# The end of a mixer stage reordered: recurrent outputs in PSUM banks of their own, stream attention one point earlier, and half of the output product and the residual's turn placed ahead of the products that need y

**Profile.** One profiled execution on the slowest core, in us unless ns is written; L12 is line 12 of the kernel. 1 busy time (PEld: TensorE's weight loads), 2 busy tenths in 40 slices (PEclk: granted clock), 3 DMA queues, 4 the chain that ended last, 5 costly groups with the idle time before them and its releaser, 6 DMA issues.

```text
span 1062.2 us, 17424 instructions; the slowest of 8 cores (1044.0 to 1062.2 us)
## 1 busy us (share of the span) xinstructions
PE 1016.7 (96%) x7518; PEld 818.7 (77%) x7518; DVE 595.5 (56%) x666; ACT 512.7 (48%) x606; POOL 79.1 (7%) x95
## 2 busy tenths in 40 slices
PE   6999999999999989999999998899999999979997
PEld 5888888888888779788777676688777878758875
DVE  4333232323112274666554634479898888768885
ACT  5332322223111353563434433567777776767773
POOL 0000000000000122050304041000000000000000
PEclk9999999999999989999999989699999999999999
DMA  7323223232222324222201056379998999768992
GB/s 218 117 82 118 101 82 117 80 119 80 100 98 80 114 79 148 88 94 82 82 2 52 23 164 236 112 244 334 350 366 299 335 349 370 247 235 266 336 377 86
DMA packets 28091, 182.16 MB, mean 171 GB/s; under 512 B 4151, under 2 KB 4935, under 8 KB 6894
## 3 DMA queue, kind: packets, MB, share of 16 engines
q1 hardware_dynamic: 28014, 181.04, 48.9%
HBM read 179.17 MB, written 1.86 MB: 170 GB/s over the span
## 4 chain that ended last, share of the span: by engine, by line
PE 85%; DVE 7%; ACT 4%; issue 3%; DMA 0%; SPq 0%; DVEq 0%; ACTq 0%
PE ps L537 68%; DVE w_lo L506 3%; ACT w_hi L490 2%; PE ps L1873 2%; PE ps L547 1%; PE ps L1854 1%; PE ps L1864 1%; PE ps L792 1%; PE ps L603 1%; PE ps L778 1%; PE ps L1831 1%; ACT junk L641 1%; PE ps L2451 1%; PE ps L668 1%; PE ps L1432 1%
## 5 line engine op out<-in xcount | busy, mean ns | idle before, releaser
L506 DVE TENSOR_TENSOR w_lo<-raw,w_hi 128x2048 fp32r<-128x2048 f32 (+1 forms) x96 | 197.8, 2073 | 139.1 <-ACT w_hi L490 139.0
L490 ACT ACTIVATE w_hi<-raw 128x2048 fp32r<-128x2048 f32 (+1 forms) x97 | 165.6, 1722 | 183.8 <-PE ps L537 183.2
L537 PE MATMUL ps<-act_hi,w_hi 128*128 128x512 f32 (+2 forms) x504 | 191.6, 380 | 4.4 <-DVE act_lo L682 3.7
L537 PE MATMUL ps<-act_lo,w_hi 128*128 128x512 f32 (+2 forms) x504 | 188.3, 374 | 0.0
L537 PE MATMUL ps<-act_hi,w_lo 128*128 128x512 f32 (+2 forms) x504 | 188.3, 374 | 0.0
L506 DVE TENSOR_TENSOR w_lo<-act_memory,w_hi 128x2048 fp32r<-128x2048 f32 x56 | 126.5, 2287 | 15.0 <-ACT w_hi L490 15.0
L537 PEld LDWEIGHTS ps<-act_hi,w_hi 128*128 128x128 f32 x504 | 96.9, 192 | 22.2 <-issue 5.2
L537 PE MATMUL ps<-w_hi,m_hi 128*128 128x512 f32 x272 | 109.9, 404 | 3.6 <-DVE w_lo L506 3.6
L537 PEld LDWEIGHTS ps<-act_hi,w_lo 128*128 128x128 f32 x504 | 96.8, 192 | 16.3
L537 PEld LDWEIGHTS ps<-act_lo,w_hi 128*128 128x128 f32 x504 | 96.9, 192 | 16.1 <-issue 0.5
L537 PE MATMUL ps<-w_hi,m_lo 128*128 128x512 f32 x272 | 107.0, 393 | 0.0
(11 more groups left out here) (352 smaller groups left out, 1484.5 us busy)
## 6 DMA issues: line engine op xcount, KB each, us to landing
raw<-in_panels SPq DMA_DIRECT2D x87, 1024.0 KB, 6.1
act_memory<-in_panels SPq DMA_DIRECT2D x56, 1024.0 KB, 9.9
x<-in_panels SPq DMA_DIRECT2D x18, 1024.0 KB, 9.6
x<-in_x SPq DMA_DIRECT2D x4, 512.0 KB, 9.1
k_cache<-in_k_cache SPq DMA_DIRECT2D x2, 1024.0 KB, 7.1
v_cache<-in_v_cache SPq DMA_DIRECT2D x2, 1024.0 KB, 8.8
consts<-in_consts SPq DMA_DIRECT2D x1, 928.0 KB, 7.5
g_post<-in_norm_g SPq DMA_DIRECT2D x1, 512.0 KB, 13.3
```

Source lines behind the costliest of these rows:

```text
L490: ins = act.activation(half_of(hi[hi_slot(i)][:, :], half), half_of(raw_slots[raw_slot(i)], half), ACT.Copy)
L506: ins = dve.tensor_tensor(half_of(lo[slot][:, :], half), half_of(raw_slots[raw_slot(i)], half), half_of(hi[slot][:, :], half).bitcast(F32) ...
L537: mm = pe.matmul(out, left[a], right[b], start=(first and n == 0), stop=(last and n == 2))
```

**Old kernel.**

| | before |
|---|---|
| median of 3 runs | 1064.8 us |
| the profiled execution | 1063.97 us, span of its slowest core (core 5) 1062.2 us |
| spans of the 8 cores | 1044.0 to 1062.2 us |
| PE / DVE / ACT busy | 1016.7 / 595.5 / 512.7 us |
| granted TensorE clock, core 5 | 0.979 of full |
| DMA | 182.16 MB, mean 171 GB/s |
| last tile's U, W and KV end | 649.96 us |
| row's turn behind the output product starts (L792) | 694.21 us |
| first product of the next FFN | 696.15 us |

**Computes.**

```python
def macaron_half(x, g_pre, g_post, w_in, w_out):
    return x + FFN_RES_SCALE * rms_norm(swiglu(rms_norm(x, g_pre), w_in, w_out), g_post)

def rwkv7_scan(s0, r, w, k, v, a_, b_):
    def step(s, inp):
        r_t, w_t, k_t, v_t, a_t, b_t = inp
        sa = jnp.einsum('bhij,bhj->bhi', s, a_t)
        s = s * w_t[:, :, None, :] + sa[..., :, None] * b_t[:, :, None, :] + v_t[..., :, None] * k_t[:, :, None, :]
        return s, jnp.einsum('bhij,bhj->bhi', s, r_t)
    ...

# even mixer (layer 0), after the projections; o_fox is softmax attention with forget biases
    s_fin, y = rwkv7_scan(s0, r_h, rh(decay), k_mod, v_h, -kk, kk * rh(a))
    ym = jnp.mean(y, axis=-1, keepdims=True)
    yv = jnp.mean(jnp.square(y - ym), axis=-1, keepdims=True)
    y = ((y - ym) * lax.rsqrt(yv + GN_EPS)).reshape(bsz, t_len, RW_WIDTH)
    y = y * rw_ln_g.astype(f32) + rw_ln_b.astype(f32)
    bonus = jnp.sum(r_h * k_mod * rw_rk.astype(f32), axis=-1, keepdims=True) * v_h
    y = (y + bonus.reshape(bsz, t_len, RW_WIDTH)) * g
    mixed = jnp.concatenate([o_fox.reshape(bsz, t_len, FOX_WIDTH), y.astype(h.dtype)], axis=-1)
    out = mixed @ w_out

# each layer: macaron_half, mixer, x + rms_norm(mixer(rms_norm(x)), ng[3]), macaron_half
# layer 0 has the even mixer, layer 1 a gated MLP mixer
```

**Patch.** The second chunk's and first chunk's outputs of the last tile go to banks 2 and 3 (in place of the back halves of banks 4 and 5, whose front halves hold the state's products), so that YA waits for the u values and not for the state's addition, and BU not for YB. A copy of the state (`out_a`) is gone: the injected state is written to `out_a` and the old one stays where it was. The stream attention starts at point 52 and not 53, its cache sums are made in two parts at 48 and 50, the first output panel's product stands at point 63 with the rounding of the attention output at 61, and the turn of the residual follows the gain spreads, ahead of both panels of y. VectorE forms the gained residual between its two pieces of y. The second half of the panels' prefetch is issued after YA1; one panel goes ahead of the even outputs' stores.

```diff
-    "last": """... tn4 qn4 bonus tn5 qn5 qn6 u0 sadd0 s0 out_a inject_b u1 sadd1 s1 yc0 yg0 yc1 yg1 yn0 y0 yn1 y1 lo0
+    "last": """gk0 gk1 tn2 qn2 bonus ... qn6 u0 sadd0 s0 inject_b u1 yc0 yg0 sadd1 s1 yc1 yg1
...
-        U W KV WS0 YB0 BU0 WS1 YB1 YA0 BU1 mean0 YA1 var0 mean1 var1""".split(),
+        U W KV WS0 YB0 BU0 YA0 WS1 YB1 mean0 YA1 BU1 mean1 var0 var1""".split(),
...
-    put("pe", 52, "cache_sums")
-    put("act", 52, "cache_sums")
+    for n in range(2):
+        put("pe", 48 + 2 * n, "cache_sums", n)
+        put("act", 48 + 2 * n, "cache_sums", n)
     for b in range(NS):
-        at = 53 + 5 * b
+        at = 52 + 5 * b
...
-    split(15, (56, 57), (57, 58))
-    put("act", 64, "fox_hi")
-    put("dve", 64, "fox_lo")
-    split(16, (66, 66), (66, 66))
-    return plan, 67
+    split(15, (53, 54), (54, 55))
+    put("act", 61, "fox_hi")
+    put("dve", 61, "fox_lo")
+    put("pe", 63, "fox_out")
+    return plan, 64
...
     def pe_YA(pe, X, step, c):
         pe.wait_ge(s_rwe, E[f"YB{c}", X])
-        pe.wait_ge(s_rwd, V[f"sadd{c}", X])
+        pe.wait_ge(s_rwa, A[f"u{c}", X])
+        pe.wait_ge(s_rwd, V[f"u{c}", X])
         for src, keys in ((v_tok, gK), (u_tok, gB[X % 2])):
             for j, h, hh in each_head():
-                mm = pe.matmul(ps[part(h), 4 + c, part(4 + j)],
+                mm = pe.matmul(ps[part(h), 2 + c, part(j)],
...
# pe_mixer, last tile
             pe_BU(pe, X, step, 0)
+            if own:
+                pe_YA(pe, X, step, 0)
             pe_beside(pe, point + 13)
             pe_WS(pe, X, step, 1)
             if own:
                 pe_YB(pe, X, step, 1)
-                pe_YA(pe, X, step, 0)
+                pe_mean(pe, step, 0)
             pe_beside(pe, point + 14)
+            if own:
+                pe_YA(pe, X, step, 1)
             pe_BU(pe, X, step, 1)
             pe_beside(pe, point + 15)
-        pe_mean(pe, step, 0)
-        pe_YA(pe, OWN, step, 1)
+        pe_mean(pe, step, 1)
         pe_var(pe, step, 0)
-        pe_mean(pe, step, 1)
         pe.wait_ge(s_rwd, V["sadd1", OWN])
-        pe.wait_ge(s_mlo, 1)
-        pe_mixer_out(pe, "even_out", mixed, ((0, 0, 0),), range(2))
+        pe_mixer_out(pe, "even_out", mixed, ((1, 1, 0),), range(2))
         pe_var(pe, step, 1)
-        pe_mixer_out(pe, "even_out", mixed, ((0, 0, 0),), range(2, 4))
-        pe_mixer_out(pe, "even_out", mixed, ((1, 1, 0),))
+        pe_mixer_out(pe, "even_out", mixed, ((1, 1, 0),), range(2, 4))
...
-        pe_spread(pe, gain_row(0, PRE_GAIN), 6)
+        pe_spread(pe, gain_row(0, POST_GAIN), 0)
+        pe_turn_x(pe, 0)
...
# dve_mixer, behind the last tile
-        dve_y_centred(dve, step, 0)
         dve_y_centred(dve, step, 1)
-        dve_beside(dve, upto, AFTER)
+        upto(EVEN_END + 3, 0)
         dve_y_scaled(dve, step, 0)
+        dve_next_x(dve, 0)
         dve_y_scaled(dve, step, 1)
         dve_y_lo(dve, step, 0)
         dve_y_lo(dve, step, 1)
...
+        upto(EVEN_END + 3, 1)
...
# SyncE, panel loads
         sp_caches(sp, 0)
+        sp_panels(sp, EVEN_END + 5, EVEN_END + 6)
         sp_even_outputs(sp)
         sp_panels(sp, EVEN_END + 2, EVEN_END + 4)
         sp_caches(sp, 1)
-        sp_panels(sp, EVEN_END + 4, EVEN_END + 8)
+        sp_panels(sp, EVEN_END + 4, EVEN_END + 5)
         sp_states(sp)
-        sp_panels(sp, EVEN_END + 8, EVEN_END + 10)
+        sp.wait_ge(s_rwe, E["YA1", OWN])
+        sp_panels(sp, EVEN_END + 6, EVEN_END + 10)
...
# before the y half of the output product
-        pe_mixer_out(pe, "even_out", mixed, ((2, 0, 1), (3, 1, 1)), low_ready=lambda e: e.wait_ge(s_rwd, len(V)),
-                     before=lambda m: pe_turn_x(pe, 0) if m == 3 else None)
+        pe_mixer_out(pe, "even_out", mixed, ((2, 0, 1), (3, 1, 1)), low_ready=lambda e: e.wait_ge(s_rwd, len(V)))
```

More of the change, by code:

```diff
@@ L85 @@
         inject_a+!""".split(),
-    "last": """gk0 gk1 tn2 qn2 tn3 qn3 tn4 qn4 bonus tn5 qn5 qn6 u0 sadd0 s0 out_a inject_b u1 sadd1 s1 yc0 yg0 yc1 yg1 yn0 y0 yn1 y1 lo0
-        lo1""".split(),
+    "last": """gk0 gk1 tn2 qn2 bonus tn3 qn3 tn4 qn4 tn5 qn5 qn6 u0 sadd0 s0 inject_b u1 yc0 yg0 sadd1 s1 yc1 yg1
+        yn0 y0 yn1 y1 lo0 lo1""".split(),
 }
@@ L92 @@
         y16 inverse+ W u0 u1""".split(),
-    "last": """t_first b_tok k_tok y12 v_tok a_tok y13 y14 G y15 y16 gate W u0 u1 yt0 y_sq0 yt1 y_log0 y_inverse0 y_sq1
+    "last": """t_first b_tok k_tok y12 v_tok a_tok gate y13 y14 G y15 y16 W u0 yt0 u1 yt1 y_sq0 y_log0 y_inverse0 y_sq1
         y_log1 y_inverse1 hi0 hi1""".split(),
@@ L99 @@
         qn5 y16 qn6 U W KV WS0 gram_b+ BU0 WS1 BU1""".split(),
-    "last": """q_turn gram_k turn_b turn_k y12 turn_v turn_a tn2 qn2 y13 tn3 qn3 bonus y14 G tn4 qn4 y15 tn5 qn5 lora_g y16 qn6
-        U W KV WS0 YB0 BU0 WS1 YB1 YA0 BU1 mean0 YA1 var0 mean1 var1""".split(),
+    "last": """q_turn gram_k turn_b turn_k y12 turn_v turn_a tn2 qn2 bonus lora_g y13 tn3 qn3 y14 G tn4 qn4 y15 tn5 qn5 y16 qn6
+        U W KV WS0 YB0 BU0 YA0 WS1 YB1 mean0 YA1 BU1 mean1 var0 var1""".split(),
 }
@@ L352, in program @@
     t9, gate, bonus, y_t = t0, t1, t5, t8
+    last_states = [state[0], out_a]
     y1 = {2: y1_2, 3: y1_3, 4: y1_4, 5: y1_5, 6: y1_6}
@@ L607, in spreads, with spread_copies @@
     def spreads(o, kind):
+        if o == 0:
+            return (3, 2, 1)[kind]
         return 3 * o + kind + 1 + (2 if o > 2 else 0)
+    def spread_copies(o, kind):
+        return 2 * o + (kind == PRODUCT_GAIN) + 1 if o else (2, 1)[kind]
     def act_spread(act, o, kind):
@@ L732, in dve_gain @@
         dve.wait_ge(s_psq, psq_count(i, half))
-        dve.wait_ge(s_gcp, 2 * gain - 1) if gain else dve.wait_ge(s_gpost, 16)
+        dve.wait_ge(s_gcp, spread_copies(gain - 1, POST_GAIN)) if gain else dve.wait_ge(s_gpost, 16)
         dve.tensor_tensor(buf[:, cols], ps[:, banks[half], :], g_post[:, cols], ALU.mult).then_inc(s_yg, 1)
@@ L763, in dve_products @@
         dve.wait_ge(s_psq, psq_count(i, half))
-        dve.wait_ge(s_gcp, 2 * o + 2)
+        dve.wait_ge(s_gcp, spread_copies(o, PRODUCT_GAIN))
         if o:
@@ L782, in pe_turn_halves @@
     def pe_turn_halves(pe, o):
-        pe.wait_ge(s_gcp, 2 * o + 2)
+        pe.wait_ge(s_gcp, spread_copies(o, PRODUCT_GAIN))
         pe_keep_warm(pe, 6)
@@ L1274, in pe_beside @@
             elif what == "cache_sums":
-                pe_cache_sums(pe)
+                pe_cache_sums(pe, *n)
             elif what == "stream_scores":
@@ L1281, in pe_beside @@
                 pe_stream_outputs(pe, *n)
+            elif what == "fox_out":
+                pe.wait_ge(s_mlo, 1)
+                pe.wait_ge(s_rwd, V["sadd0", OWN])
+                pe_mixer_out(pe, "even_out", mixed, ((0, 0, 0),))
             elif what == "stream_out_turn":
@@ L1317, in act_beside @@
             elif what == "cache_sums":
-                act.wait_ge(s_call, 1)
-                act.activation(c_all, flat[0:NS * FOXH, 6 * 512:6 * 512 + TOK + P], ACT.Copy).then_inc(s_cr, 1)
+                act.wait_ge(s_call, n[0] + 1)
+                at, size = ((0, TOK), (TOK, P))[n[0]]
+                act.activation(c_all[:, at:at + size], ps[0:NS * FOXH, 6, 0:size], ACT.Copy).then_inc(s_cr, 1)
             elif what == "stream_exponentials":
@@ L1513, in pool_q_blocks, with pe_cache_sums @@
         pool.wait_ge(s_lt, 1)
[L1515 to L1526, removed]
+    def pe_cache_sums(pe, part):
+        if part == 0:
+            pe.wait_ge(s_late, LATE)
+            pe.wait_ge(s_lt, 1)
+            pe.wait_ge(s_qb, 2 * NS)
+            pe.wait_ge(s_k4, TT)
+            for k in range(4):
+                mm = pe.matmul(ps[0:NS * FOXH, 6, k * P:TOK], f_cache[:, k, :], cst["tri_ones"][:, 0:TOK - k * P],
+                               start=(k == 0), stop=(k == 3))
+        else:
+            pe.wait_ge(s_cr, 1)
+            for k in range(4):
+                pe.matmul(ps[0:NS * FOXH, 6, 0:P], f_cache[:, k, :], cst["tri_ones"][:, P:2 * P], start=(k == 0), stop=False)
+            mm = pe.matmul(ps[0:NS * FOXH, 6, 0:P], logf_twice[:, :], cst["tri_streams"], start=False, stop=True)
+        mm.then_inc(s_call, 1)
     def pe_stream_scores(pe, b):
@@ L1532, in pe_stream_scores @@
         else:
-            pe.wait_ge(s_cr, 1)
+            pe.wait_ge(s_cr, 2)
+            pe.wait_ge(s_fox, FOXH // 2)
         for p in range(4):
@@ L1779, in pe_lora_g @@
         pe.wait_ge(s_rwd, V["sig_g", X])
-        pe.wait_ge(s_rwa, A["G", X])
+        pe.wait_ge(s_rwa, A["a_tok", X])
         for p in range(4):
@@ L1877, in pe_G @@
     def pe_G(pe, X, step):
-        pe.wait_ge(s_rwa, A["sig_a", X + 1] if X < OWN else A["a_tok", X])
+        pe.wait_ge(s_rwa, A["sig_a", X + 1] if X < OWN else A["gate", X])
         pe.wait_ge(s_rwd, V["gk1", X])
@@ L1920, in pe_WS @@
     def pe_WS(pe, X, step, c):
-        S = state[c]
+        S = last_states[c] if X == OWN else state[c]
         pe.wait_ge(s_rwd, state_ready(X, c))
@@ L1941, in pe_YB @@
     def pe_YB(pe, X, step, c):
```

(78 more changed lines are left out.)

17 lines of the change are left out of this document (2 added, 15 removed).

**Effect.** Run time stayed within half a per cent, up by 0.46%.

With the change the kernel takes 1066.24 us (median of 20 runs, lowest 1062.41), the kernel before 1060.88 us (median of 20 runs, lowest 1053.62). The ratio is 1.0046, with a 95% interval of 1.0024 to 1.0067. The median of the undisturbed runs is 1060.6 us before (15 of the 19 runs timed beside the first experiments) and 1064.0 us after (14 of 20).

A forecast was written before the change was run, and what follows sets the result against it. It took a chain of dependencies from the last tile's KV (649.96 us) to the turn (694.21 us), not TensorE's throughput, as the bound; 12 us less 2.5 gave 9.5 us off, so 1055 us, range 1049 to 1063.

The forecast's parts named there:

- Its four gains: Between last KV and row's turn: YA0 gap 3.21 us, state addition and copy about 1, fox panel about 2, residual's turn about 5.
- the three w_lo panels: VectorE, behind the third panel, before the root: two take 4.49 us; turn at about 682 us, TensorE idle some 4 us.
- The gap in YA0: Inside YA0: 3.21 us read as late instructions behind panel traffic, removed by moving three of four panels behind YA1.
- YA freed of the state's addition, and the copy gone: At YA: no wait for the state's addition and no state copy, about 1 us; YA1 ends near 659 us, not 664.3.
- The attention panels nearer full clock: Fox panel of 12 products beside the last waits: less idling brings it nearer 2.8 us, about 2 us gained.
- The residual's turn ahead of y's products: Turn of 3.78 us at low clock, behind 3.5 us idle, moves ahead of y's products: about 5 us gained.
- Half clock at the FFN's opening: Next FFN, after some 4 us of TensorE idle: may open at half clock and give back 2 to 3 us.
- The rival that was named: Late instruction fetch behind the panel burst after YA1, stream work waiting for cache, cold FFN opening: 1068 us; no separate chance given.

The follow-up runs named there:

- the first experiments: Four kernels run together: panel loads alone in the kernel before (ratio 1.0000); in the kernel after, y before the split (1.0207), turn between panels (1.0109), streams at 53 (1.0184).

**Why the prediction was wrong.**

The forecast was 1055 us; the kernel took 1066.24 us, 0.46% more than before. The forecast took 9.5 us off 1064.8 us, the median of 3 runs; the median of 20 runs of that kernel is 1060.88 us, so 3.9 us of the miss lie in the starting figure. Its four gains (3.2, about 1, about 2 and about 5 us) add up to 11.2 us and not to the 12 of its sum, which fits how far the row's turn was to move (694.2 to 682 us).

**Main cause.** The change put half of the last output panel's w_lo in front of y on VectorE. VectorE then waited 6.91 us for ScalarE's second half of that panel, which stood behind a gain copy that waited for TensorE; y's first scaling, whose input was ready at 661.7 us, started at 669.24 us, and TensorE idled 3.86 us for the gained residual. With that half panel behind y and nothing else changed, KV's end to the row's turn fell from 40.4 us to 35.7 us on the mean of the cores, and the median core from 1058.6 us to 1053.5 us. That is about the size of the measured loss (5.4 us at the median), but not of the gain that was missing: 1053.5 us is still no better than the 1051.3 us of the median core before. The prediction costed the three w_lo panels behind the output product but not this wait: it looked at how long each engine's work takes, and not at what the half panel's semaphore waits for. The page "PSUM — Partial Sum Buffer" of the Trainium skill, section "Engine vs sequencer instructions", calls the queues of ScalarE and VectorE strict FIFO; the trace agrees, as ready work stood 7.6 us behind one that was not.

**The gap in YA0: the effect was right, its reach was not.** The prediction took 3.21 us off every core. Before, only four of eight cores had such a gap, and the profile's page shows the slowest core; the other four already took 34.4 to 35.4 us from KV's end to the turn, so they had nothing to gain by it. On the four that had it, the gap and the half clock behind it cost more than was forecast: their mean is 43.1 us, that of the others 34.8 us. After the change none has it. With the load order alone changed, the gap was 1.0 to 1.8 us on four cores in place of 2.4 to 3.7 us, and the time did not change (ratio 1.0000, 0.9957 to 1.0043). So panel traffic lengthens the wait for a late block of code but is not the whole of it; that the place of the code counts as well is likely and was not tested.

**YA freed of the state's addition, and the copy gone: the time was met, mostly for another reason.** The step was that YA1 ends near 659 us, 9 us after KV's end, of which about 1 us by these two. It ended 8.7 to 9.6 us after on the eight cores. But the four cores without the gap had taken 9.2 us before, so the two are worth 0.5 us at best; the rest of core 5's way from 14.3 us is the gap and its clock. Neither was run alone.

**The attention panels nearer full clock, about 2 us: right on core 5 alone.** The 24 products with the attention output kept TensorE busy 8.7 us on core 5 before and 6.6 us after. On the four cores without the gap they had taken 6.2 us, so there was nothing to win.

**The residual's turn ahead of y's products: the 5 us did not come.** The prediction counted the idle in front of it (3.5 us) and its slow clock as gone. The idle was 3.86 us, for the reason of the main cause, and the turn ran at half clock again, 3.78 us. With the w_lo half moved, the idle is gone and the turn takes 3.05 us (2.1 to 3.6 us over the cores), and y's products end 28.1 to 29.1 us after KV's end, where the cores without the gap took 32.8 to 33.7 us before and the forecast had 27. This gain is then lost: from the end of y's products to the row's turn it takes 6.9 us, where those cores took 1.6 to 2.0 us before and the forecast had 5. So even without the main cause the turn came 35.0 to 36.0 us after KV's end, not the 32 of the forecast and no sooner than on a core without the gap before. The idle that the move removed came back in front of the row's turn.

**Half clock at the FFN's opening: right, 1.6 us.** The prediction gave back 2 to 3 us for some 4 us of idle before the row's turn. TensorE idled 2.62 us for a square on ScalarE, which stood behind three w_hi panels, and 2.47 us for the scales, 6.8 us at half clock followed on all eight cores, and the stage to the next turn took 104.7 us against 103.1 us. With the turn put back between the panels as well as the half panel behind y, 2.46 us of idle stayed and the stage took 104.4 us on the four cores that kept their clock, so the turn's place is only a small part; VectorE's 6.8 us of w_lo behind the third output panel is what stands there.

**The last tile: missed.** Nothing was allowed for it in the sum, and it took 2.5 us more (38.2 against 35.7 us). With the streams back at their old points it took 35.0 us, but the stage behind it took 2.3 us more, so most of this is work and late code that changed places; the net is 0.9 us. By the stages of the profiled executions the mean core lost 2.5, 1.5 and 1.6 us. Without the w_lo order the middle one would have been a gain of 3.2 us, all of it on the cores that had the gap.

**The rival that was named**, late code behind the panel burst plus a cold FFN at 1068 us, came near in time but not in cause. Late code did show at another place, not behind YA1 but in the last tile (0.4 to 1.8 us on every core), and the FFN did open cold; the largest loss, by the order of an engine's own work, was not thought of.

What stays open: none of nine timed executions of the kernel with the half panel behind y was undisturbed, so its gain is shown by stages and by the median core, not by a ratio of whole runs; its measured times, 1072.7 to 1114.6 us, are even longer. With the turn moved as well, two of eleven were undisturbed, at 1057.6 and 1060.4 us, level with the kernel before. Why these kernels met the clock of 0.81 more often than the changed kernel itself (6 of 20 executions) no run shows, so it is not ruled out that the moves cost whole runs what they win in the stage. Why TensorE's blocks of code come late on some cores and not on others was not settled either, and the new banks, the freed YA and the new order of y's panels were not run alone.

**What to carry to other kernels.**

Before a piece of prefetch work is put in front of critical work in an in-order engine, follow its semaphore to the instruction that raises it and to what stands ahead of that one on its engine; a half that is signalled with the other half costs the wait of both. Where the metric is the slowest of several cores, read the stage on all of them: the page's core shows the costs of the unlucky one, and a term taken from it is worth only what the next slowest core also has. Count the waits on a core without the accident before forecasting: here TensorE waited 6.0 to 6.4 us in the whole stretch, which bounds what a new order can win there. An idle removed from one place returns in front of the next join if another engine's work, here 6.8 us of w_lo, still has to be done between the third output panel and the row's turn.

**What the runs showed of the hardware that was not expected.**

- A gap of 1.0 us in the issue of TensorE's instructions was followed by 10.2 or 13.7 us at a granted half clock, as a gap of 3.7 us was by 13.7 us. How long the half clock lasts depends on there being a gap more than on its length.
- The same gap sits at the same matmul on some cores of an execution and not on others: four of eight before, four others in part with the loads changed. The spans of the cores differ by it, 1044.0 to 1062.2 us before and 1055.4 to 1060.9 us after, so this change slowed the median core by 7 us and the kernel by 5.4 us at the median.
- A single packet of code took 0.9 us itself, and TensorE went on 1.5 us after its end (656.73 plus 0.90, and 659.12 us); the other 0.8 us of the 3.21 us lay before it started, with the DMA engines 98% busy with panels. On all eight cores that had this gap, before and with the loads alone changed, the matmuls went on 2.3 to 2.5 us after the packet's start; a packet that had started 3.0 us or more ahead of that matmul left no gap.
- TensorE's granted clock has a third value here, 0.81, beside 0.5 and 1.0. In the second execution with the half panel behind y, cores 0, 1, 4 and 5 held it for 161 to 162 us from about 690 us, and their FFN took 117 to 118 us and not 104.6, while the other four were at 1.0 again after its opening. It did not meet all kernels alike: executions with a core whose mean clock is under 0.972 were 8 of 32 before, 6 of 20 after, 6 of 10 with the loads alone, 9 of 9 with the half panel behind y, 10 of 11 with the turn between the panels, 9 of 11 with both, and 4 of 4 with the streams back. No run shows why.
